# Four tokens ahead in every block, one order of strips, and a one-list tail in an inference step

## The edit

The input of each block carries four tokens ahead of its 256, and the own stage's input carries four instead of two. Each xb strip computes them (260 columns instead of 256; the other strips skip them), so the convolution's three tokens come from the block itself. Each block's recurrence is placed in the block. All seven blocks take their strips in one order: xb, xb, kc, kc, z1, z1, vc, vc. Attention of every block starts at its fifth slot. 24 units of modulation weights instead of 16 are spread over the blocks, and what stands behind the last product is written as one list with the other 8 units in it.

```diff
-C_OWN, C_SOWN = HALO, HALO + OWN
+AHEAD = 4
+WITH_AHEAD = AHEAD + BLK
+C_OWN, C_SOWN = AHEAD, AHEAD + OWN
...
-PRE_MAIN = [("strip", "xb", 0), ("strip", "xb", 1), ("z1", 0), ("z1", 1), ("strip", "kc", 0), ("strip", "kc", 1), ("vc", 0), ("vc", 1)]
-LAST_MAIN = PRE_MAIN[4:6] + PRE_MAIN[0:4] + PRE_MAIN[6:8]
+PRE_MAIN = [("strip", n, j) for n in ("xb", "kc") for j in range(2)] + [(n, i) for n in ("z1", "vc") for i in range(2)]
...
-    for g in range(last):
-        b = NO + NG * g
-        prev, late = ("own", 1) if g == 0 else (g - 1, 0)
+    for g in range(NPRE):
+        b, e = NO + NG * g, 2 if g == 0 else 0
+        if g < last:
+            at(b + e, ("sq", g + 1, 0), ("sqadd", g + 1, 0))
...
+        at(b + 1, ("conv", g, 0))
+        at(b + 2, ("conv", g, 1))
+        gates(g, b + 3)
...
+        at(b + 4, ("rgexp", g), ("rgu", g))
         for i, n in enumerate(units[g]):
-            attention(b + NG + i, n)
-        gla(g, b + 4, 1, wait=1)
-        at(b + 1 + late, ("conv", prev, 0))
-        at(b + 2 + late, ("conv", prev, 1))
-        gates(prev, b + 3 + late)
...
-        at(b + 7 + late, ("rgsqrt", prev), ("rgscan", prev))
-
-    for i, n in enumerate(range(2 * MOD_UNITS, 4 * MOD_UNITS)):
-        slot = NO + 1 + 3 * i
+            attention(b + 4 + i, n)
+        at(b + 6, ("rgsqrt", g), ("rgscan", g))
+        gla(g, b + 5, 1)
+
+    for i, n in enumerate(range(2 * MOD_UNITS, 5 * MOD_UNITS)):
+        slot = NO + 1 + 9 * i // 4
...
+    del slots[b + 8], slots[b + 9]
+    later = [("mod", n) for n in range(5 * MOD_UNITS, 6 * MOD_UNITS)]
+    slots[b + 8] = ([later[0], ("nrm", ROW_B, 0), ("nrm", ROW_B, 1), later[1], ("u", last, 0), ("glafin",), later[2], ("at", heads[3]), ("nmul", ROW_B),
+                     later[3], ("oA",), ("nsq", ROW_A), later[4], ("av", heads[3]), ("oC",), ("osp", ROW_B), ("osp", ROW_B + 1),
+                     later[5], ("nrm", ROW_A, 0), ("nrm", ROW_A, 1), ("nsq", ROW_C), later[6], ("nmul", ROW_A), ("osp", ROW_A), ("osp", ROW_A + 1),
+                     later[7], ("modrow", 5), ("nrm", ROW_C, 0), ("nrm", ROW_C, 1), ("nmul", ROW_C), ("osp", ROW_C), ("osp", ROW_C + 1)])
...
-                x, e = ((0, WIDE) if name in ("xb", "kc") else (0, NQ) if name in ("cd", "xd") else (C_OWN, C_SHALO)) if s == "own" else (0, BLK)
+                if s == "own":
+                    x, e = (0, WIDE) if name in ("xb", "kc") else (0, NQ) if name in ("cd", "xd") else (C_OWN, C_SHALO)
+                else:
+                    x, e = (0 if name == "xb" else AHEAD), WITH_AHEAD
```

More of the change, by code:

```diff
@@ L48 @@
 SPAIR = 32
-SPLIT = HALO + OWN
+SPLIT = C_SOWN
 TPB = BLK // P
@@ L181, in schedule @@
     for g in range(NPRE):
-        for i, m in enumerate(PRE_MAIN if g < last else LAST_MAIN):
+        for i, m in enumerate(PRE_MAIN):
             mains[NO + NG * g + i] = m + (g,) if m[0] == "strip" else (m[0], g, m[1])
[L186 to L189, removed]
+    at(2, ("conv", "smp", 0), ("conv", "smp", 1))
+    gates("smp", 3)
+    at(4, ("rgexp", "smp"), ("rgu", "smp"))
+    at(5, ("rgsqrt", "smp"), ("rgscan", "smp"))
+    at(6, ("rgsel",), ("conv", "own", 0))
+    at(7, ("conv", "own", 1))
+    gates("own", 8)
+    at(9, ("rgexp", "own"), ("rgu", "own"))
+    gla("own", 9, OWN // CHUNK)
+    at(11, ("rgsqrt", "own"), ("rgscan", "own"))
     gla("smp", 13, 1)
     at(13, ("kout",))
-    at(15, ("rgsqrt", "smp"), ("rgscan", "smp"))
     at(16, ("vout",))
-    at(17, ("rgsel",))
     at(NO + 1, ("dconv",), ("scc",))
-    at(NO + 3, ("dmul",))
+    at(NO + 2, ("dmul",))
     at(NO - 1, *[("hk", 0, k) for k in range(KT + 1)], ("xload", 1))
@@ L209, in schedule @@
     at(19, ("glaloc",))
-    for g in range(last):
-        b = NO + NG * g
-        prev, late = ("own", 1) if g == 0 else (g - 1, 0)
-        for i, n in enumerate(units[g]):
-            attention(b + NG + i, n)
-        gla(g, b + 4, 1, wait=1)
-        at(b + 1 + late, ("conv", prev, 0))
-        at(b + 2 + late, ("conv", prev, 1))
-        gates(prev, b + 3 + late)
[L221 to L230, removed]
-        at(b + 7 + late, ("rgsqrt", prev), ("rgscan", prev))
@@ L233, in schedule @@
-    for i, n in enumerate(range(2 * MOD_UNITS, 4 * MOD_UNITS)):
-        slot = NO + 1 + 3 * i
+    for g in range(NPRE):
+        b, e = NO + NG * g, 2 if g == 0 else 0
+        if g < last:
+            at(b + e, ("sq", g + 1, 0), ("sqadd", g + 1, 0))
+            at(b + e + 1, ("ssq", g + 1, 0), ("sq", g + 1, 1), ("sqadd", g + 1, 1))
+            at(b + e + 2, ("ssq", g + 1, 1))
+        at(b + 1, ("conv", g, 0))
+        at(b + 2, ("conv", g, 1))
+        gates(g, b + 3)
+        if g < last:
+            for k in range(KT):
+                at(b + e + 2 + k // 3, ("ht", g + 1, k), ("hk", g + 1, k))
+            at(b + e + 4, ("hk", g + 1, KT))
+            if g + 1 < last:
+                at(b + e + 4, ("xload", g + 2))
+        at(b + 4, ("rgexp", g), ("rgu", g))
+        for i, n in enumerate(units[g]):
+            attention(b + 4 + i, n)
+        at(b + 6, ("rgsqrt", g), ("rgscan", g))
+        gla(g, b + 5, 1)
@@ L235, in schedule @@
+    for i, n in enumerate(range(2 * MOD_UNITS, 5 * MOD_UNITS)):
+        slot = NO + 1 + 9 * i // 4
         at(slot, ("mod", n))
         if n % MOD_UNITS == MOD_UNITS - 1:
[L237 to L260, removed]
+            m = n // MOD_UNITS
@@ new lines, in schedule @@
+            at(slot, ("modrow", m))
+            at(slot + 3, ("modt", m), *([("modfin", 1)] if m == 4 else []))
+    b = NO + NG * last
+    heads = units[last]
+    at(b, ("xres",))
+    at(b + 1, ("split", "wo", 0), ("oAs",))
+    at(b + 2, ("split", "wo", 1), ("oAl",))
+    at(b + 3, ("qdec",))
+    norm(ROW_D, b + 3)
+    at(b + 6, ("osp", ROW_D), ("osp", ROW_D + 1), ("bfin",))
+    at(b + 7, ("nsq", ROW_B))
+    del slots[b + 8], slots[b + 9]
+    later = [("mod", n) for n in range(5 * MOD_UNITS, 6 * MOD_UNITS)]
@@ L265, in schedule @@
         plan += slots.get(s, [])
[L268 to L279, removed]
     ups = [("split", "w1", f) for f in range(FF)]
@@ L389, in build @@
         raw = [sb(f"raw{i}", [P, UNIT]) for i in range(NRAW)]
-        wring = [sb(f"wring_{h}", [P, NRING * UNIT], F32R) for h in "hl"]
+        wring = [sb(f"wring_{h}", [P, KT * WITH_AHEAD], F32R) for h in "hl"]
         n_res = RESIDENT * UNIT + KT * (Z1 + GW)
@@ L400, in build @@
         xbuf_words = [late[:, i * n_x:i * n_x + 2 * BLK] for i in range(2)]
-        xown = sb("xown", [P, 2, 3 + OWN])
+        o = sb("o", [P, KT, N])
+        xown = o[:, 6:8, :].rearrange("p k n -> p (k n)")[:, 0:2 * (3 + OWN)].rearrange("p (j n) -> p j n", j=2)
+        last_own = sb("last_own", [P, 2, 3])
         xsmp = late[:, n_xs:n_qa].rearrange("p (j n) -> p j n", j=2)
@@ L443, in build @@
         cd, bd = rg_v, rg_u[:, :, 0:N]
-        cx, cxs = cd[:, :, 0:HALO + OWN], sb("cxs", [P, 2, HALO + SOWN])
-        o = sb("o", [P, KT, N])
+        cx, cxs = cd[:, :, C_OWN - HALO:C_OWN + OWN], sb("cxs", [P, 2, HALO + SOWN])
         flat_x = xin[:, :, :].rearrange("p k n -> p (k n)")
@@ L520, in width @@
         def width(s):
-            return WIDE if s == "own" else BLK
+            return WIDE if s == "own" else WITH_AHEAD
         def mod_ranges(s):
-            return [(0, SPLIT, 0), (SPLIT, WIDE, 1)] if s == "own" else [(0, BLK, 0)]
+            return [(0, SPLIT, 0), (SPLIT, WIDE, 1)] if s == "own" else [(0, WITH_AHEAD, 0)]
         def token_cols(s, i):
@@ L529, in token_cols @@
                 return C_OWN + i * P, P
-            return (C_SAMP, SAMP) if s == "smp" else (i * P, P)
+            return (C_SAMP, SAMP) if s == "smp" else (AHEAD + i * P, P)
         def rounds(s):
@@ L629, in piece_free @@
                 weighted(eng, [u.n for u in UNITS if u.piece == old][-1])
-        def later_xb(s):
-            return "own" if s == "smp" else 0 if s == "own" else min(s + 1, NPRE - 1)
         def walk(**parts):
@@ L666, in load_block @@
                 sp.wait_ge(lo_ok, KT * (g + 1))
-                sp.dma_start(xin[:, :, 0:BLK], a["x_pre"][g]).then_inc(x_in, 16)
+                sp.dma_start(xin[:, :, 0:WITH_AHEAD], a["x_pre"][g]).then_inc(x_in, 16)
             def mod(n):
@@ L718, in n2sum @@
                 sp.wait_ge(gla_ok, 1)
-                for dst, src in ((a["rgh"][0], h_out), (a["rgh"][1], hst[1]), (a["rgc_p"], xown[:, :, OWN:OWN + 3]),
+                for dst, src in ((a["rgh"][0], h_out), (a["rgh"][1], hst[1]), (a["rgc_p"], last_own[:, :, :]),
                                  (a["rgc_s"], xsmp[:, :, SAMP:SAMP + 3]), (a["gla"][0], So[:, OWN // CHUNK - 1, :]),
@@ L883, in strip @@
                     act.activation(xown[:, j, 3:3 + OWN], b[:, C_OWN:C_OWN + OWN], ACT.Copy)
+                    act.activation(last_own[:, j, :], b[:, C_OWN + OWN - 3:C_OWN + OWN], ACT.Copy)
+                    act.activation(xown[:, j, 0:3], b[:, C_OWN - 3:C_OWN], ACT.Copy, scale=col(R_REAL, NPRE))
```

(23 more changed lines are left out.)

## The computation

```python
hn = rmsnorm(x, ln1_g) * (1.0 + sc1) + sh1
z = hn @ w_in
(qa, ka, va, lra, ra, gb, xb, qc, kc, vc, bd, cd, xd) = split_cols(z)
# A: gated linear attention on qa, ka, va with a low-rank gate (lra)
# B: recurrence on xb
xcv = causal_dwconv(xb, buf_rg, rg_conv_w) + rg_conv_b        # width 4: three tokens back
r_gate, i_gate = sigmoid(xblk @ rg_wa + rg_ba), sigmoid(xblk @ rg_wx + rg_bx)
log_a = -RG_C * r_gate * softplus(-rg_lambda)
u = sqrt(-expm1(2.0 * log_a)) * (i_gate * xcv)
hs, h_rg_new = linear_scan(exp(log_a), u, h_rg)
# C: stick-breaking attention on qc, kc, vc; D: short convolution on cd * xd, times bd (width 3)
o = concat(head_rmsnorm of A, B, C, D)
x = x + g1 * (o @ w_out)
h2 = rmsnorm(x, ln2_g) * (1.0 + sc2) + sh2
x = x + g2 * (square(relu(h2 @ mlp_w1)) @ mlp_w2)
```

## The kernel as it stood

| | us |
|---|---|
| median of 3 runs | 754.28 (754.21 to 754.67) |
| the profiled execution | 754.75 |
| its span on the slowest core (core 7) | 752.6 |
| spans of the 8 cores | 742.2 to 752.6 |
| TensorE busy | 654.1 (87%) |
| VectorE busy | 469.8 (62%) |
| ScalarE busy | 386.1 (51%) |

### Its profile

How to read it: one execution, slowest core, us unless ns; L and a number is a source line. 1 busy time by engine, 2 the same in 40 slices (tenths; PEclk the granted TensorE clock), 3 DMA queues, 4 the chain that set the end, 5 groups by cost and what they waited for, 6 DMA issues and landing times. The chain is left out here.

```text
span 752.6 us, 12471 instructions; the slowest of 8 cores (742.2 to 752.6 us)
## 1 busy us (share of the span) xinstructions
PE 654.1 (87%) x4824; PEld 584.1 (78%) x4824; DVE 469.8 (62%) x940; ACT 386.1 (51%) x709; POOL 41.3 (5%) x45
## 2 busy tenths in 40 slices
PE   2569898999878998999899987868689999999995
PEld 0159887888767887987787875538689999999995
DVE  0084637945696687878778777545666666644553
ACT  0346835335637566564756737554455555543431
POOL 0300020002020020202011000000000000000000
PEclk9979999999988999999999999779878898999998
DMA  8958423362210302012030222353545565555551
GB/s 252 337 150 219 156 74 102 85 117 52 80 34 1 112 29 85 29 56 85 1 112 29 87 85 84 112 180 106 145 93 171 172 172 165 179 179 187 177 179 74
DMA packets 32310, 89.28 MB, mean 119 GB/s; under 512 B 4251, under 2 KB 12156, under 8 KB 31996
## 3 DMA queue, kind: packets, MB, share of 16 engines
q1 hardware_dynamic: 32252, 88.48, 39.5%
HBM read 86.46 MB, written 2.01 MB: 118 GB/s over the span
## 5 line engine op out<-in xcount | busy, mean ns | idle before, releaser
L1150 DVE TENSOR_TENSOR wring_l<-raw,wring_h 128x1024 fp32r<-128x1024 f32 x85 | 104.0, 1225 | 87.8 <-ACT wring_h L816 87.7
L816 ACT ACTIVATE wring_h<-raw 128x1024 fp32r<-128x1024 f32 x85 | 89.9, 1059 | 115.6 <-PE bank L1547 115.4
L1545 PE MATMUL bank<-h_h,wring_h 128*128 128x264 f32 (+1 forms) x424 | 128.1, 302 | 8.3 <-DVE wring_l L1150 4.4
L1547 PE MATMUL bank<-h_l,wring_h 128*128 128x264 f32 (+1 forms) x424 | 126.2, 298 | 0.0
L1546 PE MATMUL bank<-h_h,wring_l 128*128 128x264 f32 (+1 forms) x424 | 126.1, 297 | 0.0
L1545 PE MATMUL bank<-wres_h,wring_h 128*128 128x264 f32 (+2 forms) x352 | 105.2, 299 | 0.0
L1546 PE MATMUL bank<-wres_h,wring_l 128*128 128x264 f32 (+2 forms) x352 | 104.0, 295 | 0.0
L1547 PE MATMUL bank<-wres_l,wring_h 128*128 128x264 f32 (+2 forms) x352 | 103.9, 295 | 0.0
L1545 PEld LDWEIGHTS bank<-h_h,wring_h 128*128 128x128 f32 x424 | 87.0, 205 | 10.6 <-issue 9.5
L1546 PEld LDWEIGHTS bank<-h_h,wring_l 128*128 128x128 f32 x424 | 86.8, 205 | 0.0
L1547 PEld LDWEIGHTS bank<-h_l,wring_h 128*128 128x128 f32 x424 | 86.6, 204 | 0.0
(11 more groups left out here) (255 smaller groups left out, 1300.9 us busy)
## 6 DMA issues: line engine op xcount, KB each, us to landing
raw<-w_in SPq DMA_DIRECT2D x64, 512.0 KB, 3.8
raw<-w_ada_in SPq DMA_DIRECT2D x36, 512.0 KB, 4.1
raw<-w_strips_in SPq DMA_DIRECT2D x17, 512.0 KB, 4.4
xin<-x_pre_in SPq DMA_DIRECT2D x7, 1024.0 KB, 6.7
raw<-w_out_in SPq DMA_DIRECT2D x8, 512.0 KB, 4.5
raw<-w_z_in SPq DMA_DIRECT2D x4, 400.0 KB, 4.3
xin<-x_own_in SPq DMA_DIRECT2D x1, 1328.0 KB, 15.2
xin<-x_res_in SPq DMA_DIRECT2D x1, 1056.0 KB, 5.0
```

The source lines that it names most:

```text
L816: act.activation(unit_halves(step)[0], raw[slot][:, 0:n], ACT.Copy).then_inc(w_hi, 1)
L1150: dve.tensor_tensor(lo, raw[slot][:, 0:n], hi.bitcast(F32), ALU.subtract).then_inc(raw_used, 1)
L1545: pe.matmul(out, w[0], x[0], start=first, stop=False)
L1547: return pe.matmul(out, w[0], x[1], start=False, stop=last)
```

## Forecast, written ahead of the run

The prediction took TensorE as the bound in the middle of the kernel. From 754.3 us it took 15 us regained before the output projection and added 5 us for closer distances in the blocks: 744 us, range 732 to 756 us.

## Timing with the edit

Run time went up by 8.7%.

The changed kernel takes 821.95 us (median of 4 runs, 818.37 to 831.02) against 754.47 us (754.21 to 755.95) before on the same chip; the ratio is 1.0867, 95% interval 1.0823 to 1.0911. The profiled run took 818.37 us and has a span of 816.2 us on core 6; the earlier trace rows come from core 7.

What follows compares the result with a forecast made beforehand.

Steps and rivals of the forecast that it cites:

- The bound: Middle of the kernel: TensorE's matmuls run nearly back to back, mostly waiting for VectorE's attention weights, 13.0 us in 285 us.
- under 1 us more per block, 5 us in all: Seven blocks: extra waiting where weighted values follow right behind vc's strip and the gate's transposes right behind z1.
- the one block that was laid out so before: The one block already in that layout waited 3.2 us for VectorE's values and 2.2 us for the gate's decay.
- the double recurrence and the second set of heads: Last block before the change: two recurrences and eight heads, four its own and four left from the block before.
- The strongest way to the other side: Two short distances cost their full 3.2 us in each of seven blocks, 22 us: 761 us; chance of slower 0.15.
- The clock: Stretch from 460 to 510 us: about 8 us lost to granted clocks of 0.67 to 0.93, besides 15 us idle.
- The tail: 15 us expected back: 460 to 510 us, up to the output projection: 15 of 23 us back as recurrence and four heads leave.
- The extra columns and small copies: Four extra columns per block cost TensorE under 1 us; the small copies they replace are small too.

## Review

### Why the prediction was wrong

The forecast was 744 us (732 to 756), faster; the kernel takes 818 to 825 us, slower by 8.7%.

The main cause of the measured outcome: the new order of the steps inside blocks 0 to 5 (strips xb, kc, z1, vc; attention from the fifth slot on; the gate of A close behind z1; the next block's norm a slot earlier) puts most of ScalarE's and VectorE's work of a block into its second half, and TensorE, which takes the same list in order, waits for them. With that order put back and all other parts of the change kept, the kernel took 748.65 us, where the kernel before took 754.5 us or more on the same chip. With the order of strips, attention and gate alone put into the kernel before, it went from 749 to 802 us.

- *The bound.* It was said that TensorE is the bound in the blocks and waits only 13 us for attention weights. That is true of the kernel before: TensorE is busy for 241 of the 264 us of blocks 0 to 5. But it was read as a property of the stage, when it was one of the order. Before, the heads of a block are worked off in the first four slots of the next, and each half of a block has about as much for ScalarE to do (14 and 12 us in block 3). The way of one head from TensorE's scores over ScalarE and VectorE back to TensorE's transposes took 5.0 us there, which TensorE filled with matmuls but for 1.6 us. Afterwards heads, recurrence, gate and norm stand in the second half (9 and 22.5 us of ScalarE), and the first head's way took 12.5 us, with TensorE idle for 7.4. Over the six blocks the mean went from 5.4 to 7.6 us, and the first head of every block took 10 us or more.
- *The step that failed: "under 1 us more per block, 5 us in all".* This was the price put on the closer distances in blocks whose load had been made even. Blocks 0 to 5 grew by 68.5 us on core 7, 11 us each: 43 us more idle time, some 17 us by the clock and some 8 us of work moved in (the last two are estimates). The load between blocks was made even, as the prediction says, and the load within a block became uneven, which it never looked at. Its evidence was there: the one block that was laid out so before waited 3.2 us for the values and 2.2 us for the gate's decay, and between 460 and 470 us TensorE was busy for 4.93 of 10 us while VectorE and ScalarE were busy for over 9. The prediction put this down to the double recurrence and the second set of heads, without a row that says so.
- *Work moved in, at no price.* The sum has no term for the four heads and five modulation units that come into the six blocks, some 8 us of TensorE, nor for the own stage, which takes on its recurrence: block 0 starts 4.4 us later on core 7 and 7.8 us later on core 6.
- *The strongest way to the other side*, the short distances at full cost in seven blocks, was the right direction, but priced at 22 us and ranked as unlikely. The two waits that it goes by are 3.2 and 2.2 us, and seven times both would have been 38 us; only the 3.2 was counted. The wait for the values came to 28.5 us, that for attention weights to 45.9 us (17.9 before), over the whole kernel. Nor is it a sum of separate distances: with the strip of the values two slots earlier their wait vanished, the wait at the transposes grew to 77.4 us, and the time was 817 to 820 us, no better.
- *Left out: ScalarE's table.* Each change between the sigmoids of the attention and the exponentials, logarithms and roots of gate, recurrence and norm asks for a load of 1.28 us. The old list has three per block, the new one seven, 28 more in all. With all of these functions in the blocks replaced by the sigmoid, the changed kernel lost 46 loads and took 783 to 785 us, some 30 us less, and the old one lost 18 loads and took 742.5 us, 12 to 18 us less. The difference, 12 to 18 us, is an estimate of what the 28 added loads cost; the other 46 us or more of the 64 are there without them. The Trainium skill, page "ScalarE: Activation LUTs", section "What ACT_TABLE_LOAD costs", gives 1283 ns for the load and about 1380 ns of drain with it for each switch to another set. The trace agrees on the first number and does not show the second, and the measurement decides: ahead of the load of 363.16 us the last activation ends at 363.14 us, and the sigmoid behind it starts at 364.45 us, 0.01 us after its end.
- *The clock.* It was counted only as a gain in the tail. In the blocks the granted clock was 0.96 where TensorE was idle 22 us of 264, and 0.88 where it was idle 65 of 332; that goes with the 17 us above. Behind the wait of 7.4 us the clock was 0.50 for 3 us, after 1.00 ahead of it.
- *The tail: 15 us expected back.* The number came out: the last block with the head norms took 17.3 us less on core 7 and 12.8 us less on core 6. The reason is only in part the one given, which was idle time and clock won back. On core 7 TensorE's idle time in it fell by 4.8 us and its busy time by 12.5 us, and some 8 us of these (the same estimate) are the heads and units that now stand in the blocks and cost there. So that the size fits is in part luck. The output projection and the MLP took 7.1 us less on core 7, at a clock of 0.97 instead of 0.92 in the same work, and 0.7 us more on core 6.
- *The extra columns and small copies* cost nothing to be seen: with them, and with the blocks' order back, the six blocks took 262 us against 264.

What stays open is how the 46 us or more divide between attention, strip order, the gate's distance and the norm's earlier slot. With the attention alone put back the ratio to before was 1.056, so its place accounts for some 23 us, and some 42 us hang on the others, in part on the 20 loads (55 against 35) that stayed.

### What to carry to other kernels

When several engines walk one list, evening out the work between stages can be lost again, as here, if the work within a stage is then bunched: before moving a step, follow one round trip (its start, each engine's turn, its return) in both orders and count what stands ahead of it in every engine's queue. Count the switches of ScalarE's function sets that a new order causes, too. And do not price a wait by its own row: here one was removed and its time appeared at the next meeting point, so only putting the order back, or trying it alone, told its worth.

### What the runs showed of the hardware

A table load of 1.283 us cost some 0.65 us of the kernel's time on average in the changed order (30 us for 46 loads) and 0.67 to 1.0 us in the old one (12 to 18 us for 18 loads), though TensorE's idle times in the blocks of the two differ by 43 us; I had expected it to be hidden in the dense order. Fewer idle microseconds did not shorten the stage in one case: the six blocks took 264 us with 22.2 us idle at a granted clock of 0.96, and 264 us with 8.2 us idle at 0.86, on two chips.
